# Softmax weights of the whole-key branches scaled by their sums and gates before they are turned, instead of products that spread the factors

## The chip, the cores and the metric

The kernel runs on one core of one Trainium2 chip. The metric is the device time of one execution in microseconds, and the number compared is the median of the runs. The engines of the core are called PE (TensorE, the matrix products), DVE (VectorE), ACT (ScalarE), POOL (GpSimd) and SP (the queue that issues transfers). Each runs its own list of instructions in order and waits on semaphores for the others. PSUM has eight banks of 128 x 512 float32, numbered 0 to 7; PE writes only there.

## The reference

The reference is one step of a two-layer decoder trunk for a prompt of 512 tokens and 8 samples of 4 tokens. The second layer is a sparse-attention layer with 16 query heads in 4 groups, whose output is the gated sum of three branches:

```python
p = _masked_softmax(s, mask)              # selected and window branch: all keys up to the query
o_sel = jnp.einsum('bghqk,bgqkd->bqghd', p, vb)
...
y = (o * g[..., None]) * jax.nn.silu(z)   # g: gate of the branch and head, z: a projection
y = jnp.sum(y, axis=2) @ w_out            # sum over the three branches
```

At this length 8 selected blocks of 64 keys exist and 16 may be taken, so the selected branch sees every key up to the query, and so does the window branch with its window of 512. These two are the whole-key branches. For a query row, its exponentials e, their sum s, its gate g and its values V, what is wanted is (g / s) * (e V) * silu(z).

## The kernel before

The work is a row of stages; the change lies in `stage_keys` (line 2285), the prompt's two whole-key branches with the samples' work woven in. It works on 64 **pairs** of heads, in the order branch v, half of the heads gp, tile i of 128 query rows, head hh. The two heads of a pair are called par 0 and par 1. A pair of tile i sees w = 128 (i + 1) keys: 128, 256, 384 or 512. Four pairs with one (v, gp, i) form a **unit**, of which there are 16.

Each engine has one loop over **steps** n. Text and rows call a step by the number of the pair whose scores it makes. The lists of the engines, written out by hand, are:

- PE in step n (line 2363 on): the scores of pair n into two banks (L2375, L2379); a piece of the samples' work in steps n mod 8 = 0 to 4 (turning sample keys L2388, sample scores L2398 to L2409, turning sample weights L2417, sample values L2429 and L2432); in the even steps below 48 the projection that gives z, one bank of 16 products (L2069, `z_bank`); the **turn** of pair n - 1, which is the transposition of its exponentials P (L2443), two banks; and in step 4u + 6 unit u's spreading products (L2452) and its values product (L2463).
- DVE in step n: the negated row maxima of pair n (L2549); the samples' copies; `keep` of pair n - 1, the copy of the turned P of par 0 out of PSUM (L2353); `gate`, which finishes z in the even steps (L2559, L2561); in step 4u + 5 `weights(u)` (L2574, L2576); in step 4u + 7 `out(u)` (L2582, L2588).
- ACT in step n: the exponentials of pair n, par 0 and then par 1, each with its row sums (L2521); the samples' exponentials; a tanh for z (L2506); `keep` of par 1 (L2351).
- POOL adds the result of `out(u)` to the output rows (L2663).

The factors g / s belong to query rows, which are partitions as long as P is not turned, and are columns in the result of the values product. Before, they are therefore applied at the end: `weights(u)` makes the eight columns rc = g / s of a unit, PE spreads them over a bank by eight products of rc against the identity (32-bit products are two passes, so 16 instructions), and `out(u)` multiplies that bank by z, and the values by the outcome:

```python
m = pe.matmul(b[64 * par:64 * par + 64, 128 * hh:128 * hh + 128],
              rc[:, u % 2, HPG * par + hh:HPG * par + hh + 1].to_broadcast([128, DH]), k.ident[:, :],
              start=True, stop=True)
```

Banks are handed out in turn by `open_bank`, which goes round the first `k.nring` banks, 6 before; PE waits there until the earlier user of the bank is drained. The values product has bank 6 of its own and the spreading products bank 7. `Steps.then` makes an engine wait for its own instruction before it goes on.

Of the kernel before, what the change touches and what calls it, by code (L numbers as in the profile page):

```python
# [8 lines left out]
ALU = mybir.AluOpType  # L9
ACT = mybir.ActivationFunctionType  # L10
# [5 lines left out]
T = 512  # L16
# [14 lines left out]
HPG = H // G  # L31
# [95 lines left out]
def open_at(pe, k, key, bank):  # L127

    n = k.bank_turns[bank]
    if n:  # L130
        pe.wait_ge(k.bank_free[bank], n)
    k.bank_turns[bank] = n + 1
    k.bank_of[key] = (bank, n + 1)
    return k.ps[:, bank], k.bank_full[bank]


def full_bank(eng, k, key):

    bank, n = k.bank_of[key]
    eng.wait_ge(k.bank_full[bank], n)  # L140
    return k.ps[:, bank], k.bank_free[bank]


def drained(eng, k, key):

    bank, n = k.bank_of[key]
    eng.wait_ge(k.bank_free[bank], n)
# [2137 lines left out]
def stage_keys(nc, k, ctx):  # L2285

    def sb(name, shape, dt=F32):  # L2290
        return ctx.enter_context(nc.sbuf_tensor(name, shape, dt))
    TURN = 1
# [1 line left out]
    PT = sb("PT", [128, 2, 2, NT, HPG, 128])  # L2294
    nmx = sb("nmx", [128, 4, 2])
    sm = sb("sm", [128, NT, H])
    rc = sb("rc", [128, 2, 8])
    tmp = sb("tmp", [128, 2, T])
    KTs0 = k.cmp_rows[:, 0:2 * T].rearrange("p (a t) -> p a t", a=2)
    zr = k.cmp_rows[:, 2 * T:3 * T]  # L2300
    sP = k.cmp_rows[:, 3 * T:3 * T + TA]
    sPT = k.arena[:, KD * TA:KD * TA + T + 128]

# [2 lines left out]
    ss = sb("ss", [128, 3])  # L2306
    raw = k.arena[:, (NT + 1) * D:(NT + 1) * D + 4096].rearrange("p (s r x) -> p s r x", s=2, r=4)
    zt = k.masks
    block = ctx.enter_context(nc.Block())
    units = [(v, i, gp) for v in range(2) for gp in range(2) for i in range(NT)]  # L2310
    pairs = [(v, i, gp, hh) for v, i, gp in units for hh in range(HPG)]
# [24 lines left out]
    def unit_at(n, behind):  # L2336

        n -= behind
        return n // HPG if 0 <= n < NP and n % HPG == HPG - 1 else None

    def keep(eng, n, par):
        v, i, gp, hh = pairs[n]
        u = n // HPG
        if hh == 0 and u >= 2:
            bank, c = k.bank_of[("O", u - 2)]
            eng.wait_ge(k.bank_full[bank], c)
        b, free = full_bank(eng, k, ("T", n, par))
        dst = PT[:, u % 2, par, 0:i + 1, hh, :]
        src = b[:, 0:128 * (i + 1)].rearrange("p (j q) -> p j q", q=128)
        if par:  # L2350
            eng.activation(dst, src, ACT.Copy).then_inc(free, 1)  # L2351
        else:
            eng.tensor_copy(dst, src).then_inc(free, 1)  # L2353
# [10 lines left out]
    def _(pe):  # L2364
        z_features(pe, k, 1, 0)
        for n in range(STEPS):
# [70 lines left out]
            if TURN <= n < NP + TURN:  # L2437
                i = pairs[n - TURN][1]
                for par in range(2):
                    drained(pe, k, ("A", n - TURN, par))  # L2440
                    b, full = open_bank(pe, k, ("T", n - TURN, par))
                    for j in range(i + 1):
                        m = pe.transpose(b[:, 128 * j:128 * j + 128], P[:, (n - TURN) % 2, par, 128 * j:128 * j + 128], k.ident[:, :])  # L2443
                    m.then_inc(full, 1)
            u = unit_at(n, TURN + 2)
            if u is not None:
                v, i, gp = units[u]
                pe.wait_ge(k.rc_ready, u + 1)
                b, full = open_at(pe, k, ("Rc", u), 7)
                for hh in range(HPG):  # L2450
                    for par in range(2):
                        m = pe.matmul(b[64 * par:64 * par + 64, 128 * hh:128 * hh + 128],  # L2452
                                      rc[:, u % 2, HPG * par + hh:HPG * par + hh + 1].to_broadcast([128, DH]), k.ident[:, :],
                                      start=True, stop=True)
                m.then_inc(full, 1)
                for hh in range(HPG):
                    for par in range(2):
                        drained(pe, k, ("T", HPG * u + hh, par))
                b, full = open_at(pe, k, ("O", u), 6)
                for j in range(i + 1):  # L2460
                    for par in range(2):
                        g = 2 * gp + par
                        m = pe.matmul(b[64 * par:64 * par + 64, :], k.V[:, v, j, DH * g:DH * g + DH],  # L2463
                                      PT[:, u % 2, par, j, :, :].rearrange("p h q -> p (h q)"), start=j == 0, stop=j == i)
                m.then_inc(full, 1)
# [33 lines left out]
    @block.scalar  # L2499
    def _(act):  # L2500
        def tangent(br, c, m, no):
            if no:
                act.wait_ge(k.gate_done, no)
            b, _ = full_bank(act, k, ("z", br, HPG * c + m % HPG, m // HPG))
            w = 256 + S * (m // HPG)
            act.activation(zt[:, 0:w], b[:, 0:w], ACT.Tanh, scale=0.5).then_inc(k.gate_exp, 1)  # L2506

        for m in range(2 * HPG):
            tangent(1, 0, m, m)
        for n in range(STEPS):  # L2510
            if n < NP:
                v, i, gp, hh = pairs[n]
                w = 128 * (i + 1)
                for par in range(2):
                    act.wait_ge(k.mx_ready, max_no["A", n, par])
                    b, free = full_bank(act, k, ("A", n, par))
                    if n >= 2:
                        bank, c = k.bank_of[("T", n - 2, par)]
                        act.wait_ge(k.bank_full[bank], c)
                    h = head(n, par)  # L2520
                    act.activation(P[:, n % 2, par, 0:w], b[:, 0:w], ACT.Exp, bias=nmx[:, n % 4, par:par + 1],  # L2521
                                   accum_out=sm[:, i, h:h + 1]).then_inc(free, 1)
            q = two(n, SCORES)
            if q is not None:
                act.wait_ge(k.mx_ready, max_no["sA", q])
                if q:
                    bank, c = k.bank_of[("sTn", q - 1)]
                    act.wait_ge(k.bank_full[bank], c)
                    act.wait_ge(k.ss_used, q)
                b, free = full_bank(act, k, ("sA", q))  # L2530
                act.activation(sP[:, 0:T], b[:, :], ACT.Exp, bias=snmx[:, 2:3], accum_out=ss[:, 0:1]).then_inc(free, 1)
                b, free = full_bank(act, k, ("sN", q))
                act.activation(sP[:, T:TA], b[:, 0:S], ACT.Exp, bias=snmx[:, 2:3], accum_out=ss[:, 1:2]).then_inc(free, 1)
            if gates_at(n) is not None:
                tangent(*gates_at(n)[0], 2 * HPG + n // 2)
            if TURN <= n < NP + TURN:
                keep(act, n - TURN, 1)

    @block.vector
    def _(dve):  # L2540
# [22 lines left out]
            dve.sem_inc(free, 1)  # L2563
            dve.sem_inc(k.gate_done, 1)

        def weights(u):
            v, i, gp = units[u]
            for hh in range(HPG):
                for par in range(2):
                    drained(dve, k, ("A", HPG * u + hh, par))  # L2570
            if u >= 2:
                bank, c = k.bank_of[("Rc", u - 2)]
                dve.wait_ge(k.bank_full[bank], c)
            st.then(dve.reciprocal(rc[:, u % 2, :], sm[:, i, 8 * gp:8 * gp + 8]))  # L2574
            g0 = H * (v + 1) + 8 * gp
            dve.tensor_tensor(rc[:, u % 2, :], rc[:, u % 2, :], k.gt[:, i, g0:g0 + 8], ALU.mult).then_inc(k.rc_ready, 1)  # L2576

        def out(u):
            v, i, gp = units[u]
            z_ready(dve, k, v + 1, gp)  # L2580
            b, free = full_bank(dve, k, ("Rc", u))
            st.then(dve.tensor_tensor(zr[:, :].rearrange("p (h q) -> p h q", h=HPG), b.rearrange("p (h q) -> p h q", h=HPG),  # L2582
                                      k.z[:, HPG * gp:HPG * gp + HPG, 128 * i:128 * i + 128], ALU.mult))
            dve.sem_inc(free, 1)
            if u >= 2:
                dve.wait_ge(k.added, u - 1)
            b, free = full_bank(dve, k, ("O", u))
            st.then(dve.tensor_tensor(tmp[:, u % 2, :], b[:, :], zr[:, :], ALU.mult))  # L2588
            dve.sem_inc(free, 1)
            dve.sem_inc(k.o_free, 1)  # L2590

# [5 lines left out]
        for n in range(STEPS + 1):  # L2597
# [46 lines left out]
                keep(dve, n - TURN, 0)  # L2644
            if gates_at(n) is not None:
                gate(*gates_at(n)[0], 2 * HPG + n // 2)
            u = unit_at(n, TURN + 1)
            if u is not None:
                weights(u)
            u = unit_at(n, TURN + 3)  # L2650
            if u is not None:
                out(u)

    @block.gpsimd
    def _(pool):
# [124 lines left out]
def build(nc, a, outs):  # L2780

    k = Ctx()
    with ExitStack() as ctx:
# [3 lines left out]
        def sem(name):  # L2787
            return ctx.enter_context(nc.semaphore(name))
# [96 lines left out]
        k.cs_ready = sem("cs_ready")  # L2885
        k.cr_ready = sem("cr_ready")
        k.rc_ready = sem("rc_ready")
        k.added = sem("added")
        k.os_gated = sem("os_gated")
        k.o_free = sem("o_free")  # L2890
# [130 lines left out]
```

## Time and profile before

| what | us |
|---|---|
| median of 3 runs (1536.88 to 1540.80) | 1539.73 |
| time of the profiled execution | 1538.08 |
| its span, first to last instruction | 1536.40 |
| first scores of `stage_keys` (step 0) | 1153.8 |
| first scores of step 48, from which no z is left to make | 1399.3 |
| end of the last values product | 1468.3 |

All times of rows are counted from the start of the span. In a timeline row the columns are the start, the length of the merged group, the engine, the line, the operation with output and inputs, and the number of instructions; in brackets stand the idle time before it and who ended that. In a row of groups the busy time and the mean length in ns follow the bar. The stretch from 1153.8 to 1468.3 is where the change acts.

### The profile page before, as it was taken

How to read it: one execution, taken by the hardware profiler on the slowest of the kernel's cores; microseconds unless marked ns; L12 is line 12 of the kernel's file. 1: busy time of each engine (PE TensorE's matmuls, PEld its weight loads, DVE VectorE, ACT ScalarE, POOL GpSimd, SP SyncE). 2: the span in 40 equal slices, each digit the busy share in tenths (PEclk: the TensorE clock that was granted, in tenths of full speed). 3: DMA queues.
4: the chain of work that ended last, by engine and by line, in shares of the span. 5: the costliest groups of instructions: out<-in, count | busy, mean ns of one | idle time of the engine just before them, and what ended most of it. 6: DMA issues, size and time to landing. Idle time of an engine off the chain costs nothing. (4 is left out here: it accounts for less than half of the span.)

```text
span 1536.4 us, 24936 instructions
## 1 busy us (share of the span) xinstructions
PE 1408.2 (92%) x9613; PEld 1025.1 (67%) x9613; DVE 715.0 (47%) x1415; ACT 487.3 (32%) x1139; POOL 183.8 (12%) x231
## 2 busy tenths in 40 slices
PE   4899899999987799997979999999999999999877
PEld 4899645464632798775757999886675555555555
DVE  4676446675756532536523231014134445455646
ACT  5232525242421422426312321221103333233433
POOL 5231141313120100000100210100000000010010
PEclk9899999999998899998989999988999999999988
DMA  7330336768686432223423350030223213131321
GB/s 211 137 137 28 89 125 217 262 205 269 209 278 230 155 107 80 103 99 128 139 84 117 103 168 1 6 110 2 96 81 103 64 46 128 40 97 53 99 76 59
DMA packets 93835, 182.07 MB, mean 119 GB/s; under 512 B 10855, under 2 KB 24835, under 8 KB 92515
## 3 DMA queue, kind: packets, MB, share of 16 engines
q1 hardware_dynamic: 90998, 164.88, 32.5%
q0 software_dynamic: 2720, 15.60, 3.1%
q8 instruction: 78, 1.28, 0.4%
q14 instruction: 39, 0.32, 0.1%
HBM read 133.82 MB, written 54.95 MB: 123 GB/s over the span
## 5 line engine op out<-in xcount | busy, mean ns | idle before, releaser
L2069 PE MATMUL ps<-xnT,wring 128*64 128x256 f32 (+1 forms) x1536 | 183.7, 397 | 1.3 <-PEq L2772 1.3
L2069 PEld LDWEIGHTS ps<-xnT,wring 128*64 128x64 f32 x1536 | 111.9, 138 | 64.1 <-issue 6.0
L1011 DVE SCALAR_TENSOR_TENSOR wring<-wring,nbw,ps 128x512 f32<-128x512 f32 x128 | 86.9, 741 | 60.2 <-PE ps L662 60.1
L2521 ACT ACTIVATE P<-ps,nmx 128x128 f32<-128x128 f32 (+3 forms) x128 | 66.3, 523 | 122.7 <-DVE nmx L2549 122.7
L405 PE MATMUL ps<-xuh,wuh 128*128 128x256 f32 (+1 forms) x256 | 79.1, 309 | 11.5 <-DVE wring_low L352 10.8
L1406 PE MATMUL ps<-wh,xl 128*128 128x512 f32 x224 | 89.2, 398 | 0.0
L2549 DVE TENSOR_REDUCE nmx<-ps 128x1 f32<-128x128 f32 (+3 forms) x128 | 56.8, 486 | 63.7 <-PE ps L2379 57.6
L1227 PE MATMUL ps<-xh,wh 128*128 128x256 f32 (+1 forms) x256 | 75.0, 293 | 7.1 <-DVE xl L1273 7.0
L406 PE MATMUL ps<-xul,wuh 128*128 128x256 f32 (+1 forms) x256 | 77.6, 303 | 0.0
L407 PE MATMUL ps<-xuh,wring_low 128*128 128x256 f32 (+1 forms) x256 | 77.4, 302 | 0.0
L1228 PE MATMUL ps<-xl,wh 128*128 128x256 f32 (+1 forms) x256 | 74.3, 290 | 0.0
L1229 PE MATMUL ps<-xh,wl 128*128 128x256 f32 (+1 forms) x256 | 73.9, 289 | 0.0
L1829 PE MATMUL ps<-cRh,cwh 128*128 128x384 f32 x192 | 67.1, 349 | 0.4 <-DVE cwl L1912 0.4
L1616 DVE TENSOR_TENSOR cRl<-ps,cRh 128x512 fp32r<-128x512 f32 x36 | 23.2, 686 | 94.9 <-ACT cRh L1609 94.9
L1831 PE MATMUL ps<-cRh,cwl 128*128 128x384 f32 x192 | 65.1, 339 | 0.0
L1830 PE MATMUL ps<-cRl,cwh 128*128 128x384 f32 x192 | 65.1, 339 | 0.0
L2375 PE MATMUL ps<-KT,Qp 64*128 64x128 f32 (+3 forms) x256 | 52.3, 483 | 13.0 <-ACT P L2521 13.0
L2353 DVE COPY PT<-ps 128x128 f32<-128x128 f32 (+3 forms) x64 | 30.9, 483 | 66.4 <-PE ps L2443 65.7
L1359 DVE TENSOR_TENSOR wring_low<-wring,wh 128x512 fp32r<-128x512 f32 x64 | 40.9, 682 | 43.7 <-PE ps L1370 42.9
L1993 PE MATMUL ps<-xnT,wring 128*128 128x256 f32 (+1 forms) x256 | 58.9, 393 | 2.2 <-PEq L2989 2.2
L405 PEld LDWEIGHTS ps<-xuh,wuh 128*128 128x128 f32 x256 | 52.5, 205 | 11.9 <-issue 5.9
L2663 POOL TENSOR_TENSOR arena<-arena,tmp 128x512 f32<-128x512 f32 x16 | 20.3, 1268 | 318.0 <-DVEq L2590 318.0
(484 smaller groups left out, 3053.4 us busy)
## 6 DMA issues: line engine op xcount, KB each, us to landing
wring<-in_state_C_dram SPq DMA_DIRECT2D x64, 512.0 KB, 5.1
out_dram<-wring SPq DMA_DIRECT2D x64, 512.0 KB, 5.3
wring<-in_a_w_up_dram SPq DMA_DIRECT2D x8, 2048.0 KB, 8.0
wring<-in_b_w_in_dram SPq DMA_DIRECT2D x8, 2048.0 KB, 8.8
wring<-in_a_w_down_dram SPq DMA_DIRECT2D x4, 2048.0 KB, 8.8
craw<-in_cache_kv_dram SPq DMA_DIRECT2D x64, 128.0 KB
arena<-in_cache_kv_dram SPq DMA_DIRECT2D x32, 256.0 KB, 3.8
arena<-in_cache_win_dram SPq DMA_DIRECT2D x8, 1024.0 KB, 6.2
```

The costliest lines, as they stand in the source:

```text
L405: pe.matmul(b[:, 0:t1 - t0], w_hi, x_hi, start=kt == 0, stop=False)
L406: pe.matmul(b[:, 0:t1 - t0], w_hi, x_lo, start=False, stop=False)
L407: m = pe.matmul(b[:, 0:t1 - t0], w_lo, x_hi, start=False, stop=kt == KD - 1)
L1011: dve.scalar_tensor_tensor(out=c, in0=c, scalar=nbws[:, h % 2, 2 * S + s:2 * S + s + 1], in1=b[:, :], op0=ALU.mult, op1=ALU.add).then_inc( ...
L1227: pe.matmul(out, w_hi, x_hi, start=kt == 0, stop=False)
L1228: pe.matmul(out, w_hi, x_lo, start=False, stop=False)
L1229: m = pe.matmul(out, w_lo, x_hi, start=False, stop=kt == KD - 1)
L1406: m = pe.matmul(b, x_lo, w_hi, start=False, stop=last and kt == KD - 1)
L1829: pe.matmul(b[:, 0:CROW], w_hi, r_hi, start=j == 0, stop=False)
L1830: pe.matmul(b[:, 0:CROW], w_hi, r_lo, start=False, stop=False)
L2069: m = pe.matmul(b[64 * par:64 * par + 64, 0:t1 - t0], w[:, kt, x:x + DH], k.xnT[:, kt, t0:t1], start=kt == 0, stop=kt == KD - 1)
L2521: act.activation(P[:, n % 2, par, 0:w], b[:, 0:w], ACT.Exp, bias=nmx[:, n % 4, par:par + 1], accum_out=sm[:, i, h:h + 1]).then_inc(free, 1)
```

## The change

Pair n's exponentials are multiplied by g / s in place, before they are turned: par 0 by DVE and par 1 by ACT, in step n, as the last thing either does in that step. The spreading products go, and with them `weights(u)`, the bank they used and the first half of `out(u)`. The values product moves to bank 7 and the ring gets bank 6, so that it has 7 banks. PE's turn of a pair waits for the scaled rows instead of the exponentials.

```diff
-    rc = sb("rc", [128, 2, 8])
+    rc = sb("rc", [128, 2, 2])
...
+    k.nring = 7
...
                 for par in range(2):
-                    drained(pe, k, ("A", n - TURN, par))
+                    pe.wait_ge(k.scaled_act if par else k.scaled_dve, n - TURN + 1)
                     b, full = open_bank(pe, k, ("T", n - TURN, par))
...
-                pe.wait_ge(k.rc_ready, u + 1)
-                b, full = open_at(pe, k, ("Rc", u), 7)
-                for hh in range(HPG):
-                    for par in range(2):
-                        m = pe.matmul(b[64 * par:64 * par + 64, 128 * hh:128 * hh + 128],
-                                      rc[:, u % 2, HPG * par + hh:HPG * par + hh + 1].to_broadcast([128, DH]), k.ident[:, :],
-                                      start=True, stop=True)
-                m.then_inc(full, 1)
...
-                b, full = open_at(pe, k, ("O", u), 6)
+                b, full = open_at(pe, k, ("O", u), 7)
...
                 keep(act, n - TURN, 1)
+            if n < NP:
+                act.wait_ge(k.rc_ready, n + 1)
+                rows = P[:, n % 2, 1, 0:w]
+                act.activation(rows, rows, ACT.Copy, scale=rc[:, n % 2, 1:2]).then_inc(k.scaled_act, 1)
...
-        def weights(u):
...
+        def scale(n):
+            v, i, gp, hh = pairs[n]
+            for par in range(2):
+                drained(dve, k, ("A", n, par))
+            if n >= 2:
+                dve.wait_ge(k.scaled_act, n - 1)
+            h0, g0 = 8 * gp + hh, H * (v + 1) + 8 * gp + hh
+            r = rc[:, n % 2, :]
+            st.then(dve.reciprocal(r, sm[:, i, h0:h0 + HPG + 1:HPG]))
+            st.then(dve.tensor_tensor(r, r, k.gt[:, i, g0:g0 + HPG + 1:HPG], ALU.mult))
+            dve.sem_inc(k.rc_ready, 1)
+            rows = P[:, n % 2, 0, 0:128 * (i + 1)]
+            dve.tensor_scalar(rows, rows, rc[:, n % 2, 0:1], None, ALU.mult).then_inc(k.scaled_dve, 1)

         def out(u):
             v, i, gp = units[u]
             z_ready(dve, k, v + 1, gp)
-            b, free = full_bank(dve, k, ("Rc", u))
-            st.then(dve.tensor_tensor(zr[:, :].rearrange("p (h q) -> p h q", h=HPG), b.rearrange("p (h q) -> p h q", h=HPG),
-                                      k.z[:, HPG * gp:HPG * gp + HPG, 128 * i:128 * i + 128], ALU.mult))
-            dve.sem_inc(free, 1)
             if u >= 2:
                 dve.wait_ge(k.added, u - 1)
             b, free = full_bank(dve, k, ("O", u))
-            st.then(dve.tensor_tensor(tmp[:, u % 2, :], b[:, :], zr[:, :], ALU.mult))
+            st.then(dve.tensor_tensor(tmp[:, u % 2, :].rearrange("p (h q) -> p h q", h=HPG), b.rearrange("p (h q) -> p h q", h=HPG),
+                                      k.z[:, HPG * gp:HPG * gp + HPG, 128 * i:128 * i + 128], ALU.mult))
...
-            u = unit_at(n, TURN + 1)
-            if u is not None:
-                weights(u)
             u = unit_at(n, TURN + 3)
             if u is not None:
                 out(u)
+            if n < NP:
+                scale(n)
```

The two semaphores `scaled_dve` and `scaled_act` are new.

## Rows read from the trace of the kernel before

**Rows 1.** The page's busy time of each engine, its share and its instructions.
```profile
PE 1408.2 (92%) x9613; PEld 1025.1 (67%) x9613; DVE 715.0 (47%) x1415; ACT 487.3 (32%) x1139; POOL 183.8 (12%) x231
```

**Rows 2.** Windows: stretch, length, busy of PE, PEld, DVE, ACT, POOL, granted clock, DMA.
```profile
1153.80:1399.30 245.50, 238.88 (x2202) 139.35 (x2200) 118.01 (x297) 87.00 (x285) 14.61 (x11) 1.00 0.26 80
1399.30:1468.30 69.00, 59.30 (x511) 33.78 (x510) 41.28 (x96) 27.76 (x94) 6.32 (x5) 0.95 0.26 66
```

**Rows 3.** Timeline of PE: spreading and values products of units 0 and 15.
```profile
1182.91 1.09 PE L2452 MATMUL ps<-ident,rc 128*64 128x128 f32 x16
1183.84 1.03 PE L2463 MATMUL ps<-PT,V 128*64 128x512 f32 x4
...
1462.34 1.98 PE L2452 MATMUL ps<-ident,rc 128*64 128x128 f32 x16 [2.14 <-DVE rc L2576]
1464.11 4.17 PE L2463 MATMUL ps<-PT,V 128*64 128x512 f32 x16
```

**Rows 4.** Timeline of PE: z of step 4, turn of pair 3, scores, turn of pair 4.
```profile
1172.60 3.67 PE L2069 MATMUL ps<-xnT,wring 128*64 128x256 f32 x32
1176.21 0.44 PE L2443 MATMUL ps<-ident,P 128*128 128x128 f32 x2
1176.58 0.70 PE L2375 MATMUL ps<-KT,Qp 64*128 64x256 f32 x4
...
1177.33 0.61 PE L2443 MATMUL ps<-ident,P 128*128 128x128 f32 x4
```

**Rows 5.** Timeline of DVE: the same time.
```profile
1176.58 0.29 DVE L2353 COPY PT<-ps 128x128 f32<-128x128 f32 x1 [3.38 <-PE ps L2443]
1176.80 0.42 DVE L2561 SCALAR_TENSOR_TENSOR z<-masks,ps 128x256 f32<-128x256 f32 x1
1177.54 0.76 DVE L2549 TENSOR_REDUCE nmx<-ps 128x1 f32<-128x256 f32 x2 [0.32 <-PE ps L2379]
...
1178.77 0.17 DVE L2576 TENSOR_TENSOR rc<-rc,gt 128x8 f32<-128x8 f32 x1
```

**Rows 6.** Groups of DVE, shapes apart: scalings of float32 rows in SBUF.
```profile
L1167 DVE TENSOR_SCALAR arena<-arena,mv,rr 128x512 f32<-128x512 f32 x16 | 7.7, 544 | 0.1
...
L300 DVE TENSOR_SCALAR xt<-xt,rstd 128x1024 f32<-128x1024 f32 x4 | 3.0, 753 | 0.1
```

**Rows 7.** Groups of ACT, shapes apart: SBUF rows with one operand per partition.
```profile
L958 ACT ACTIVATE wring<-nb,cols 128x384 f32<-128x384 f32 x4 | 2.4, 598 | 0.0
...
L958 ACT ACTIVATE wring<-nb,cols 128x128 f32<-128x128 f32 x4 | 1.5, 386 | 0.0
```

**Rows 8.** Waits of PE, steps 0 to 47, then from 48: total, times, longest.
```profile
PE ps L2375 <- ACT P L2521: 6.4, 11, 0.7
...
PE ps L2375 <- ACT P L2521: 6.6, 8, 2.0
```

**Rows 9.** Timeline of DVE and ACT: maxima and exponentials of pair 61, 512 keys.
```profile
1449.41 1.29 DVE L2549 TENSOR_REDUCE nmx<-ps 128x1 f32<-128x512 f32 x2 [0.24 <-PE ps L2379]
...
1450.13 0.69 ACT L2521 ACTIVATE P<-ps,nmx 128x512 f32<-128x512 f32 x1 [1.15 <-DVE nmx L2549]
...
1451.38 0.20 ACT L2521 ACTIVATION_READ_ACCUMULATOR P<-ps,nmx 128x1 f32 x1
```

**Rows 10.** Timeline of POOL and DVE near the end: the add and the factors.
```profile
1461.00 1.26 POOL L2663 TENSOR_TENSOR arena<-arena,tmp 128x512 f32<-128x512 f32 x1 [13.32 <-DVEq L2590]
...
1461.55 0.19 DVE L2574 RECIPROCAL rc<-sm 128x8 f32<-128x8 f32 x1
1461.78 0.51 DVE L2576 TENSOR_TENSOR rc<-rc,gt 128x8 f32<-128x8 f32 x1
```

**Rows 11.** Timeline of PE: scores of step 63, and the last turn.
```profile
1455.99 1.13 PE L2375 MATMUL ps<-KT,Qp 64*128 64x512 f32 x4
...
1458.88 1.32 PE L2443 MATMUL ps<-ident,P 128*128 128x128 f32 x8 [0.66 <-ACT P L2521]
```

**Rows 12.** A window of 1 us near the end, columns as in rows 2.
```profile
1462.00:1463.00 1.00, 0.66 (x6) 0.66 (x8) 0.29 (x1) 0.00 (x0) 0.27 (x1) 0.50 0.00 0
```

More of the change, by code:

```diff
@@ L2296, in stage_keys @@
     sm = sb("sm", [128, NT, H])
-    rc = sb("rc", [128, 2, 8])
+    rc = sb("rc", [128, 2, 2])
     tmp = sb("tmp", [128, 2, T])
     KTs0 = k.cmp_rows[:, 0:2 * T].rearrange("p (a t) -> p a t", a=2)
-    zr = k.cmp_rows[:, 2 * T:3 * T]
     sP = k.cmp_rows[:, 3 * T:3 * T + TA]
@@ L2564, in gate @@
             dve.sem_inc(k.gate_done, 1)
-        def weights(u):
[L2567 to L2576, printed above, removed]
+        def scale(n):
[11 more added lines that the diff above has]
+            dve.tensor_scalar(rows, rows, rc[:, n % 2, 0:1], None, ALU.mult).then_inc(k.scaled_dve, 1)
         def out(u):
@@ L2887, in build @@
         k.rc_ready = sem("rc_ready")
+        k.scaled_dve = sem("scaled_dve")
+        k.scaled_act = sem("scaled_act")
         k.added = sem("added")
```

## The prediction

> **What bounds the kernel now.** I read the page's table of engines first: PE is busy 92% of the span, DVE 47%, ACT 32% [rows 1]. A share over the whole span hides stages, so the windows come next. Steps 0 to 47 of the stage take 245.5 us with PE busy 238.9: PE's own list is the bound. Steps 48 on take 69.0 with PE busy 59.3: there the loop between PE, DVE and ACT decides in part [rows 2]. Two prices follow. In steps 0 to 47 PE time taken away is gained unless a wait takes its place; a microsecond on DVE or ACT costs nothing while PE has other work. From step 48 the length of the loop counts.
>
> **What goes.** The spreading products: from their start to that of the values product behind them pass 0.93 us [rows 3]. Units 0 to 10 do this in the first 48 steps: 11 x 0.93 = 10.2 us. Units 11 to 15 do it later, unit 15 at the end of a wait of 2.14 us for the factors and in 1.77 us [rows 3]. The first half of `out(u)` goes from DVE, 16 times, and the pair of small operations per unit.
>
> **What comes, on DVE.** For each of the 64 pairs a reciprocal, a product of two columns and a scaling of w columns. The reciprocal starts 0.23 ahead of the product [rows 10], which takes 0.17 [rows 5]; with some 0.18 for the signal to ACT (an estimate: the gap from the end of `gate`, 1177.22, to the next maximum, 0.32 with two signals [rows 5], less one signal) the scaling starts 0.57 after the reciprocal. The trace scales rows in SBUF in 0.544 us at 512 columns with two column operands and in 0.753 at 1024 with one [rows 6]. From the pair the slope is 0.21 per 512 columns at least; half a 1024 is 0.377, the lower bound for 512, and 0.544 the upper. I take 0.49, near the upper, for it has the same width, and 0.42, 0.35 and 0.29 for 384, 256 and 128.
>
> **On ACT.** A copy scaled by one column per row, in place. The nearest rows with one operand per partition are 0.386 at 128 and 0.598 at 384 [rows 7], which on one line gives 0.70 at 512. ACT begins when DVE does and ends 0.1 to 0.2 later, while PE still turns par 0: no cost.
>
> **The new wait.** The turn of pair n - 1 waits for the scaled rows. On DVE scaling n stands behind `keep` of pair n - 1, `gate` and `out`, and `keep` needs the turn of pair n - 1. So from one turn to the next there is now a loop over DVE, and behind the scaling on DVE are queued the next maxima, for which ACT and through it PE's banks wait. Three kinds of steps have to be told apart.
>
> *Even steps below 48.* Between the scores and the turn PE makes z for 3.6 us [rows 4] or more. The scaling of the odd pair before is ready by then, even behind `out`. Cost nothing; were the z products not there, it would be the cost of the last kind below.
>
> *Odd steps below 48.* The turn of pair n - 1 has only the scores of pair n ahead of it. In step 5 before: turn of pair 3 at 1176.21, scores at 1176.58, turn of pair 4 at 1177.33 [rows 4]. After: `keep` starts 0.37 after the turn [rows 4, 5], `gate` ends at 1177.22 [rows 5], 0.35 later the reciprocal, 0.57 the scaling, 0.35 its length at 256 columns, 0.1 the signal: 1178.6. The turn is 1.27 us late. With 512 columns DVE's pieces grow by some 0.5 and PE's turn and scores by some 0.6 (an estimate, by the columns): 1.1. These are steps n mod 8 = 5, three of each width: 3 x 1.27 + 3 x 1.1 = 7.1 us. In steps n mod 8 = 1 a turn of sample keys stands between, some 1.0 us, and leaves 0.2 to 0.7 by width, and the copies behind the maxima then hold the sample scores as long: six, together 2.7 (an estimate by the same sum). In steps n mod 4 = 3 the values product stands between: only the three where that product is shortest, 1.03 [rows 3], lose 0.3 each, 0.9.
>
> *The ring.* PE waits 6.4 us in 11 places for exponentials that hold a bank [rows 8]. With seven banks the order of opening gives: scores of steps n mod 8 = 4 wait for par 0 of the pair before instead of par 1, some 0.6 earlier (half of the 1.45 in rows 9 and less at fewer keys), in five places of six. But the first of the six, step 3, comes 0.55 later, having no values product to cover the scaling. Net gain some 2.0.
>
> Sum of steps 0 to 47: -10.2 + 7.1 + 2.7 + 0.9 - 2.0 = -1.5 us.
>
> *From step 48.* No z covers the scaling, so pairs follow at the length of the loop: at 512 columns 0.72 from the first maximum to the first exponential, 1.45 to the end of the second with its sums [rows 9], 0.1 signal, 0.57, 0.49: 3.3 us, against at most 2.4 that PE needs for scores (1.13) and turn (1.32) [rows 11]. A loop of four pairs is lengthened further by the add on POOL. Row first: while POOL added from 1461.00 to 1462.26, the product of the factors took 0.51 instead of 0.17 and ended at 1462.29, as POOL did; the reciprocal in the same time took its 0.19 [rows 10]. In the new order `out(u)` sets off that add some 0.3 us before the product of the same step, so the product waits some 1.0 us, 15 times; eleven of them lie below step 48, under z.
>
> The Trainium skill, page "SBUF — State Buffer", section "SBUF: two separate sides", says the same of this pair of ports: a DVE operation with two SBUF inputs, or in a 2-port mode, and a GpSimd operation exclude each other for a whole instruction. By the rule a one-input reciprocal in SBUF might be held too, and then its 0.22 would come after the add: the sum would be 0.2 more at each of the four places that count, 0.9 in all. The row has it run beside the add, and I keep to the row.
>
> Walked through with these lengths, units 11 to 13 give back what they save (0.9 each) and step 60 begins 0.3 late. The loops of pairs 60 to 62 put the scores of step 63, at 1455.99 before [rows 11], 2.5 late. The last turn then waits for maxima, exponentials, `out(14)`, the add and the scaling: 6.15 us behind these scores where it was 2.89 [rows 11], so 5.75 late in all. From there to the values product it needs 1.75 us (turn and copy) where it was 5.23 with the wait and the products [rows 3, 11]: 2.3 late. PE is then idle for some 4 us before the last turn, and behind 2.14 us of idling [rows 3] the granted clock before fell to 0.50, its 1.2 GHz level, for the products that followed [rows 12]; I add 0.5 for a slower turn. From step 48: +2.8 us.
>
> Sum: -1.5 + 2.8 = +1.3 us. On the profiled execution's 1538.08 that is 1539.4; that execution lies 1.65 below the median shown, so I say 1541 for the median. A measurement of this kernel can tell 0.3%, 4.6 us, from no change; +1.3 is inside it.
>
> **Rivals.** *Covered after all, faster.* The turns of odd steps come late by half of what I have (the scaling at its lower bound, 0.377 for 512, and signals of 0.1), and the loops from step 48 cost nothing net. For it: all the added time is on engines 47% and 32% busy [rows 1]. Against: they are in one chain with PE, not beside it. Time: -10.2 + 5.4 - 2.0 = -6.8, or 1533.
>
> *The clock, slower.* From step 48 PE stands idle 1 to 2 us in each pair, and a clock of 0.50 makes its products twice as long. Before, one such idle time sufficed near the end [rows 12]; the mean there was 0.95 [rows 2]. It decides if the clock falls four times more, each holding 2 us of products through some 4 us: +8 on +1.3, 1549. Against: a PE that waits has slack to be slow in, and waits of 2.0 us stand in the stretch before [rows 8] with that mean.
>
> *The loop holds everywhere, slower.* If the scaling of par 0 also waits for the add, or ACT's comes 0.5 late, the odd steps below 48 lose 0.5 more in 12 places: +6 on +1.3, 1547.
>
> That the change does not do what it says is no rival: the products stand in PE's list and leave it, and the waits are in the list that stays.
>
> **How the numbers follow.** The forecast, some 1536 to 1545, gets 0.5; covered after all 0.2; the clock 0.2; the loop everywhere 0.1. Range: 1533 to 1549, from the first rival to the second, which also holds the bounds of the scaling (64 x 0.1 either way, a third of it on the path: 2 us). Faster by over 0.3% is the first rival, 0.2; slower is the second and the third, 0.3; 0.5 remains within. Forecasts of both signs stand near each other: alone, the likeliest has 1536 to 1545.
>
> **What the profile after would show.** Right: no row of spreading products; PE idle before the turn, ended by the scaled rows of DVE, 1.0 to 1.3 us in steps 5, 13, 21, 29, 37, 45 and 1 to 2 us in most steps from 48; the product of the factors at up to 1.2 us where the add runs; steps 0 to 47 some 1.5 us shorter than 245.5, the rest of the stage 2 to 3 longer than 69.0. Wrong: turns in odd steps that do not wait; a stage end that moves by over 4.6 us; a granted clock of 0.5 in several stretches behind step 48.

## The result and the profile after

The kernel got slower by a little: 1544.67 us (median of 20 runs, 1539.93 to 1548.68) against 1539.76 (20 runs of the kernel before, 1535.92 to 1544.85). The ratio is 1.0032 with a 95% interval of 1.0021 to 1.0043, so +4.9 us, 3.2 to 6.6. The forecast was +1.3, 1541 in a range of 1533 to 1549: the time lies in the range, and +1.3 lies below this interval.

The profiled execution took 1542.45 us, span 1540.7, against 1538.08. First the engines, from the page, to be read beside [rows 1]:

```profile
PE 1400.4 (91%) x9357; PEld 1014.2 (66%) x9357; DVE 752.4 (49%) x1559; ACT 523.8 (34%) x1203; POOL 187.7 (12%) x231
```

256 PE instructions are gone and DVE and ACT have 37 us more each. Then the windows, columns as in [rows 2]: steps 0 to 47, from step 48 to the last values product, that product, and the rest of the span.

```profile
1154.70:1400.40 245.70, 233.72 (x2024) 130.39 (x2022) 147.56 (x406) 113.03 (x332) 14.62 (x11) 0.99 0.26 80
1400.40:1470.50 70.10, 54.24 (x417) 30.52 (x416) 50.02 (x131) 37.65 (x111) 6.32 (x5) 0.90 0.25 65
1470.50:1475.50 5.00, 5.00 (x16) 1.52 (x16) 0.00 (x0) 0.00 (x0) 0.00 (x0) 0.72 0.00 0
1475.50:1540.70 65.20, 50.85 (x256) 38.88 (x256) 35.61 (x55) 25.21 (x48) 9.17 (x2) 0.93 0.23 79
```

Before, cut at the same places, the end was:

```profile
1464.10:1468.30 4.20, 4.18 (x19) 1.18 (x16) 0.69 (x1) 0.00 (x0) 0.00 (x0) 0.86 0.00 0
1468.30:1536.40 68.10, 53.69 (x256) 40.10 (x256) 37.34 (x55) 25.20 (x48) 3.18 (x2) 0.88 0.21 76
```

From landmarks in the two timelines: steps 0 to 47 take 245.67 us (before 245.46); from step 48 to the start of the last values product 70.06 (64.83); that product 5.02 (4.17); the rest of the span is 2.9 shorter, its clock 0.93 instead of 0.88; and step 0 starts 0.93 later, in stages that the change does not touch. 0.93 + 0.21 + 5.23 + 0.85 - 2.85 = 4.37, the difference of the spans. So what is lost on balance is lost behind step 48. The waits and the clock there are the suspects.

The waits of PE, steps 0 to 47, then from step 48 (total, times, longest):

```profile
PE ps L2444 <- DVE P L2575: 7.8, 11, 1.3
PE ps L2376 <- ACT P L2514: 2.7, 9, 0.4
...
PE ps L2444 <- DVE P L2575: 13.9, 9, 3.9
PE ps L2456 <- ACT PT L2352: 0.9, 1, 0.9
PE ps L2376 <- ACT P L2514: 0.8, 2, 0.6
```

The banks' waits of [rows 8], 6.4 and 6.6, shrank to 2.7 and 0.8, and waits for DVE's scaled rows (L2575) stand in their place. The first of the kind that the prediction walked through is in step 5. PE, then DVE:

```profile
1178.73 0.70 PE L2376 MATMUL ps<-KT,Qp 64*128 64x256 f32 x4
1179.37 0.28 PE L2380 MATMUL ps<-causb,identb 128*128 128x128 bf16 x2
1181.00 0.66 PE L2444 MATMUL ps<-ident,P 128*128 128x128 f32 x4 [1.34 <-DVE P L2575]
```

```profile
1178.96 0.42 DVE L2558 SCALAR_TENSOR_TENSOR z<-masks,ps 128x256 f32<-128x256 f32 x1
...
1180.08 0.17 DVE L2571 RECIPROCAL rc<-sm 128x2 f32<-128x2 f32 x1 [0.70 <-DVE z L2558]
1180.28 0.16 DVE L2572 TENSOR_TENSOR rc<-rc,gt 128x2 f32<-128x2 f32 x1
1180.59 0.35 DVE L2575 TENSOR_SCALAR P<-P,rc 128x256 f32<-128x256 f32 x1 [0.15 <-DVE rc L2572]
```

The turn starts 2.27 us after the scores where it was 0.75 [rows 4], so it is 1.52 late (forecast 1.27); for 1.34 of that PE stands idle. In steps 13, 21, 29, 37 and 45 PE stands idle for 0.81, 1.00, 0.81, 0.99 and 0.81 us. The scaling took the 0.35 that was forecast.

The end of the stage, on PE, DVE and POOL:

```profile
1461.55 1.13 PE L2376 MATMUL ps<-KT,Qp 64*128 64x512 f32 x4
...
1467.63 1.97 PE L2444 MATMUL ps<-ident,P 128*128 128x128 f32 x8 [3.85 <-DVE P L2575]
...
1470.48 5.02 PE L2456 MATMUL ps<-PT,V 128*64 128x512 f32 x16 [0.88 <-ACT PT L2352]
```

```profile
1464.68 0.68 DVE L2583 TENSOR_TENSOR tmp<-ps,z 128x512 f32<-128x512 f32 x1
1465.70 0.17 DVE L2571 RECIPROCAL rc<-sm 128x2 f32<-128x2 f32 x1 [0.34 <-DVE tmp L2583]
1465.90 1.03 DVE L2572 TENSOR_TENSOR rc<-rc,gt 128x2 f32<-128x2 f32 x1
1467.09 0.49 DVE L2575 TENSOR_SCALAR P<-P,rc 128x512 f32<-128x512 f32 x1
```

```profile
1465.65 1.26 POOL L2658 TENSOR_TENSOR arena<-arena,tmp 128x512 f32<-128x512 f32 x1 [15.21 <-DVEq L2586]
```

The last scores start 5.56 us later than in [rows 11], 4.63 without the 0.93 from upstream. Then PE waits for 3.85 us: the product of the two factors took 1.03 us, because it began inside the add, and ended with it. The turn behind the wait took 1.97 us where 1.32 stood in [rows 11], and the values product 5.02 where 4.17 stood in [rows 3]. Both begin in a stretch of half clock (the last of the rows that follow). Between step 0 and the end of the last values product five stretches of some 3 to 7 us stand below full clock; one microsecond out of each:

```profile
1388.00:1389.00 1.00, 1.00 (x4) 0.00 (x0) 0.53 (x3) 0.78 (x2) 0.00 (x0) 0.50 0.00 0
...
1406.00:1407.00 1.00, 1.00 (x8) 0.78 (x7) 0.82 (x4) 0.53 (x2) 0.00 (x0) 0.50 0.00 0
...
1427.00:1428.00 1.00, 1.00 (x4) 0.00 (x0) 0.68 (x3) 0.73 (x2) 0.00 (x0) 0.50 1.06 225
...
1437.00:1438.00 1.00, 1.00 (x7) 1.00 (x6) 1.00 (x3) 0.83 (x3) 0.00 (x0) 0.50 0.08 20
...
1468.00:1469.00 1.00, 1.00 (x7) 1.00 (x6) 0.22 (x1) 0.00 (x0) 0.00 (x0) 0.50 0.00 0
```

The kernel before has two such stretches there, at 1420 to 1424 and 1461 to 1465. PE is busy all through these microseconds, at 1.2 GHz.

### The profile page after: what moved, and what is told of

It is laid out like the page before. It is cut to its first block and busy times, and to the rows that moved or that the text cites. A ratio compares the mean times of both kernels' runs of the same rounds, so it can differ in the third digit from the quotient of the medians.

```text
span 1540.7 us, 24664 instructions
## 1 busy us (share of the span) xinstructions
PE 1400.4 (91%) x9357; PEld 1014.2 (66%) x9357; DVE 752.4 (49%) x1559; ACT 523.8 (34%) x1203; POOL 187.7 (12%) x231
## 5 line engine op out<-in xcount | busy, mean ns | idle before, releaser
L2444 PE MATMUL ps<-ident,P 128*128 128x128 f32 x320 | 50.5, 291 | 22.0 <-DVE P L2575 21.8
L2444 PEld LDWEIGHTS ps<-ident,P 128*128 128x128 f32 x320 | 36.2, 146 | 36.7 <-DVE P L2575 27.0
```

## The experiments

Three theories stood. **Loop**: the scaling lengthens the circle from turn to turn over DVE, and PE waits for it. **Add**: POOL's add holds up DVE's work on the factors. **Clock**: the waits lower PE's clock, and the products after them run slow. All ratios are to the kernel before, from five rounds. In the table, the stretches are of the profiled execution, in us, and "tail" runs from the start of step 48 to the start of the last values product (O); "clock" is the tail's granted clock.

| kernel | median | ratio, 95% interval | steps 0-47 | tail | clock | O |
|---|---|---|---|---|---|---|
| before | 1539.76 | 1 | 245.46 | 64.83 | 0.96 | 4.17 |
| after | 1544.67 | 1.0032 (1.0021-1.0043) | 245.67 | 70.06 | 0.90 | 5.02 |
| e1_no_scale | 1515.97 | 0.9839 (0.9818-0.9860) | 231.72 | 52.51 | 1.00 | 3.65 |
| e2_out_last | 1541.38 | 1.0007 (0.9993-1.0021) | 245.37 | 66.79 | 0.89 | 4.97 |
| e3_scale_first | 1534.58 | 0.9945 (0.9924-0.9966) | 233.28 | 69.11 | 0.89 | 6.61 |
| e4_fill | 1541.94 | 1.0004 (0.9995-1.0013) | 245.69 | 66.75 | 1.00 | 3.66 |
| e5_add_late | 1536.25 | 0.9980 (0.9967-0.9993) | 245.34 | 63.11 | 0.97 | 5.11 |
| e6_first_late | 1525.48 | 0.9913 (0.9897-0.9930) | 231.24 | 64.87 | 0.93 | 6.13 |
| e7_first_late_fill | 1522.26 | 0.9886 (0.9870-0.9903) | 231.24 | 62.85 | 1.00 | 3.65 |
| e8_six_banks | 1547.73 | 1.0057 (1.0036-1.0079) | 251.04 | 70.81 | 0.90 | 5.24 |
| e9_three_recip | 1529.12 | 0.9920 (0.9899-0.9941) | 231.45 | 67.04 | 1.00 | 3.65 |
| e10_before_fill | 1537.86 | 0.9984 (0.9971-0.9998) | 245.46 | 63.98 | 0.97 | 3.60 |

**e1: the price of the scaling.** The factors' sums and both scalings are left out, and the turn waits for the exponentials again; the output lacks g / s.

```diff
-                    pe.wait_ge(k.scaled_act if par else k.scaled_dve, n - TURN + 1)
+                    drained(pe, k, ("A", n - TURN, par))
...
-            if n < NP:
-                scale(n)
```

> The scaling of the exponentials is left out altogether (reciprocal, product and both scalings; the turn waits for the exponentials again), so the output lacks the factors g / s. What is left is the gain side of the change: no spreading products, one operation less in out, seven banks. Loop theory (the scaling stands in the chain between a turn and the next and costs all that the products gave): steps 0 to 47 take 245.5 - 10.2 - 2 = 233 us, the stretch from step 48 to the last values product 58 to 60, in all 15 to 18 us under before, ratio about 0.989. Clock theory (the loss comes from TensorE's granted clock, because a PE that is less full falls to 1.2 GHz): the clock behind step 48 stays at 0.90 or below here too, and the gain is under 12 us.

Measured: 0.9839, 24.8 us below before, 29.7 below after. Both stretches of the stage shrink:

```profile
1152.40:1384.10 231.70, 228.49 (x2024) 129.70 (x2022) 108.17 (x265) 86.85 (x285) 14.64 (x11) 1.00 0.28 85
1384.10:1436.60 52.50, 48.20 (x416) 26.48 (x414) 35.40 (x80) 27.76 (x94) 6.01 (x5) 1.00 0.33 86
```

So the change without its scaling (no spreading products, a shorter `out`, one bank more) is worth 24.8 us, and the scaling takes 29.7 back. In steps 0 to 47 PE's busy time falls from 238.88 [rows 2] to 228.49, the 10.4 of the products, and its idle time from 6.6 to 3.2, mostly waits for exponentials that hold a bank. In the tail 12.3 go: the products of five units, the wait of 2.14 for the factors [rows 3], and most of the banks' 6.6 [rows 8]. Nothing falls to half clock there. Both sides of the sum are larger than any theory had, and the expectation of the loop theory, 15 to 18, was too low too.

**e2: scaling ahead of `out`.** On DVE, `scale(n)` is moved ahead of `out(u)`, so the add starts behind the scaling.

```diff
+            if n < NP:
+                scale(n)
             u = unit_at(n, TURN + 3)
             if u is not None:
                 out(u)
-            if n < NP:
-                scale(n)
```

> In DVE's list the scaling of a pair comes ahead of out, so that POOL's add no longer starts just before the product of the factors. Loop theory: no product of the factors over 0.2 us in steps 4u + 7; PE's wait before the last turn falls from 3.85 to about 2 us; the stretch from step 48 to the last values product from 70.1 to about 66; steps 0 to 47 as before within 1; in all 3 to 5 us less than after, ratio to before about 1.000. Clock theory: the same waits become shorter but the clock keeps falling in that stretch; under 2 us less than after.

Measured: 1.0007, 3.9 us less than after, though the two intervals touch at 1.0021. No product of the factors is held any more (none over 0.164 us), and the wait before the last turn falls from 3.85 to 2.4. The tail is 3.3 shorter; its clock is no better (0.89). A scaling behind `out` and the add is dear, but it is not all of the loss.

**e3: scaling first below step 48.** In the steps that make z, DVE scales ahead of `keep` and `gate`, and ACT ahead of its tanh; behind step 48 as after.

```diff
+            if n < NP and gates_at(n) is not None:
+                scale(n)
             if TURN <= n < NP + TURN:
                 keep(dve, n - TURN, 0)
...
-            if n < NP:
+            if n < NP and gates_at(n) is None:
                 scale(n)
```

> In the even steps below 48 DVE and ACT scale the pair as soon as its exponentials are there, ahead of keep, gate and the tanh, while PE makes z. Loop theory: the waits for scaled rows in steps 0 to 47 go from 7.8 us in 11 places to under 1; steps 0 to 47 take 236 to 238 us instead of 245.7; the stretch behind is unchanged; in all 7 to 9 us less than after, ratio to before about 0.998. Clock theory: steps 0 to 47 lose only the one stretch at half clock, 1.7 us; in all 2 us less than after.

Measured: 0.9945, 13.4 us less than after, more than the 7 to 9 that were expected. Steps 0 to 47, and their waits:

```profile
1160.60:1393.90 233.30, 228.91 (x2026) 129.86 (x2024) 147.87 (x406) 110.96 (x332) 14.63 (x11) 1.00 0.28 84
```

```profile
PE ps L2376 <- ACT P L2514: 3.0, 9, 0.7
...
PE ps L2444 <- DVEq L2564: 0.3, 1, 0.3
```

DVE does the same 148 us of work, and the turn's waits are gone but for 0.3: 12.4 us come back, more than their 7.8, for a late turn costs more than the wait before it (see below), and the stretch of half clock in step 46 is gone too. It is the place in the list that costs, not the work: with the scaling first, `keep` and `gate` wait instead, and z covers them.

**e4: PE kept busy in its waits.** Products of the identity, that nobody reads, stand in PE's list ahead of the wait for par 0 in eleven steps from 48, 3 to 14 of them (`FILL`), in the bank that the turn then overwrites.

```diff
+                    for j in range(idle):
+                        pe.matmul(b[:, 0:128], k.ident[:, :], k.ident[:, :], start=True, stop=True)
+                    if idle:
+                        pe.wait_ge(k.scaled_dve, n - TURN + 1)
```

> Where PE waits for scaled rows in steps 48 to 64, it makes 3 to 14 products of the identity with itself into the bank of the turn, which the turn overwrites (0.2 us each, fewer than the wait holds). Clock theory: the granted clock from step 48 to the last values product goes from 0.90 to 0.97 or more, the last values product takes 3.6 us instead of 5.0, and the time falls by 3 to 5 us against after. Loop theory: the clock may stay up, but the loop over DVE and ACT has the same length; the time changes by under 1.5 us.

Measured: 1.0004, 4.3 us less than after, with intervals apart. From step 48, and the last values product:

```profile
1398.00:1464.80 66.80, 60.92 (x519) 38.56 (x519) 49.84 (x131) 37.42 (x111) 6.34 (x5) 1.00 0.26 68
1464.80:1468.40 3.60, 3.60 (x16) 1.20 (x16) 0.00 (x0) 0.00 (x0) 0.00 (x0) 1.00 0.00 0
```

The loop is as it was, DVE and ACT do the same, PE does 51 products more (102 instructions), and the tail is 3.3 shorter and the last product 1.4. The clock theory holds for this share.

**e5: the add later.** Only the signal that lets POOL add is moved, from the end of `out(u)` to behind `scale(n)`.

```diff
-            dve.sem_inc(k.o_free, 1)
...
             if n < NP:
                 scale(n)
+            if u is not None:
+                dve.sem_inc(k.o_free, 1)
```

> out stays ahead of the scaling in DVE's list, and only the signal that sets off POOL's add is given behind the scaling. If POOL's add beside the factors is what made the loop longer (port theory): products of the factors 0.16 us everywhere and scalings without the 1.1 us ones, PE's wait before the last turn 3.85 to 2.9, the stretch from step 48 to the last values product 70.1 to 67 or less, and in all about as much as with out behind the scaling, 3 to 4 us less than after. If it was out's own 1.0 us ahead of the scaling (order theory): under 1.5 us less than after.

Measured: 0.9980, 8 us less than after, twice what was expected. Of the traces' difference 7 us lie in the tail; steps 0 to 47 stay at 245.34. The product of the factors over the stage (least, median, largest ns), after and then e5:

```profile
L2572 DVE TENSOR_TENSOR rc<-rc,gt x64: 160/161/1048, 1161.4 to 1465.9; 128x2 f32<-128x2 f32 x64
```

```profile
L2572 DVE TENSOR_TENSOR rc<-rc,gt x64: 160/161/163, 1160.8 to 1459.8; 128x2 f32<-128x2 f32 x64
...
1399.50:1462.60 63.10, 50.56 (x415) 27.32 (x415) 46.42 (x131) 37.38 (x111) 6.75 (x5) 0.97 0.27 72
...
PE ps L2444 <- DVE P L2575: 9.3, 7, 2.9
```

In after, each of the five adds from step 48 held one of DVE's pieces by 0.8 to 0.9 us: four times the product, once the scaling. In e5 DVE's busy time there falls from 50.02 to 46.42, PE's waits from 13.9 to 9.3, and the clock rises from 0.90 to 0.97. One moved signal is worth more than the whole loss. e2 frees the product from the add too and gives 3.9, with the clock at 0.89. What e5 has beyond that may be clock; why the clock holds better in e5 than in e2 is not shown.

**e6: e3 and e5 together.**

> The scaling first in the even steps below 48, and the signal to POOL behind the scaling. The two act on different stretches, so the gains should add: 10 + 3 us less than after, ratio to before about 0.992 (0.990 to 0.995). If the clock decides in the stretch from step 48, the second gain stays out: 0.9945 as with the first alone.

Measured: 0.9913. By the ratios e3 gave 13.4 us against after and e5 8.0; both together give 18.3. The first 48 steps are at 231.24, as in e1, with every scaling done. What was left is behind step 48, with the clock at 0.93.

**e7: e6 with the filling of e4**, in nine steps and fewer products.

> The kernel of the run before with products of the identity in PE's waits from step 48 (fewer than the waits hold). Clock theory: granted clock 0.97 or more from step 48 to the last values product, 3 to 5 us less than without the fill, ratio to before about 0.989. Loop theory: within 1.5 us of the run without the fill.

Measured: 0.9886, 1522.26 us, 17.6 below before: faster than both kernels. Clock 1.00 in the whole stage, last values product 3.65. The filling is worth 4.2 us by the ratios, though the intervals of e6 and e7 overlap a little.

**e8: six banks again.** `k.nring = 6`, the freed bank left unused.

> After with the ring of 6 banks as before (bank 6 stands idle). The seventh bank was credited with 2 us in steps 0 to 47. If so: waits of the scores for exponentials go from 3.5 us in 11 places to 6 to 9, steps 0 to 47 take 247 to 249 us, in all 2 to 5 us more than after. If the bank matters little: within 1.5 us of after.

Measured: 1.0057, 3.9 us more than after. Steps 0 to 47 are 5.4 longer than after, by the waits for exponentials (7.9 instead of 2.7):

```profile
PE ps L2444 <- DVE P L2575: 8.0, 11, 1.3
PE ps L2376 <- ACT P L2514: 7.9, 11, 0.9
```

The seventh bank is part of the gain, beside the products, and it is worth more than the 2 us that it was credited with.

**e9: the loop made longer.** e7 with two more reciprocals of the two columns in each pair, which change nothing in the result, since the second undoes the first.

> The best kernel so far (scaling first, late signal, fill) with two more reciprocals per pair, each the inverse of the one before, so that the factor stays the same; 0.19 us each, 0.38 for a pair, 24 us of DVE over the 64 pairs. Loop theory: in steps 0 to 47 they cost nothing (within 1 us), since PE is the bound there; from step 48 they stand in the loop and cost 0.38 for each pair that PE waits for, 8 to 13 of 16, so 3 to 5 us, and the ratio to before goes from 0.9886 to about 0.991. If DVE time as such counted, 24 us more; if the loop did not bind, nothing.

Measured: 0.9920, 0.0034 or 5.2 us more than e7.

The stretches of e7, then of e9:

```profile
1157.10:1388.30 231.20, 228.51 (x2024) 129.77 (x2022) 139.42 (x406) 112.24 (x332) 15.31 (x11) 1.00 0.27 85
1388.30:1451.20 62.90, 57.18 (x489) 34.99 (x489) 46.27 (x131) 37.42 (x111) 6.76 (x5) 1.00 0.28 72
...
1159.60:1391.00 231.40, 228.53 (x2024) 129.73 (x2022) 154.21 (x500) 110.27 (x332) 15.38 (x11) 1.00 0.28 85
1391.00:1458.10 67.10, 57.48 (x489) 35.06 (x489) 51.76 (x165) 37.44 (x111) 6.76 (x5) 1.00 0.26 68
```

15 us more work on DVE cost 0.2 us in steps 0 to 47; 5.5 us more cost 4.2 behind step 48, at the same clock of 1.00. That is the loop theory by itself: behind step 48 a microsecond on DVE costs some three quarters of a microsecond, below it costs nothing once it stands in the right place.

**e10: the kernel before with filling.** Eight products of the identity in PE's wait for the factors of unit 15.

> A control: the kernel before with eight products of the identity with itself in PE's one long wait at the end, for the factors of unit 15, overwritten by the spreading products. Clock theory: the spreading products take 0.92 us instead of 1.77 and the last values product 3.6 instead of 4.17, so 1 to 2 us less than before (0.999). If filling helped in itself, by as much as in the kernel after, 4 us.

Measured: 0.9984, 2.5 us less than before.

```profile
1464.69 1.09 PE L2457 MATMUL ps<-ident,rc 128*64 128x128 f32 x16 [0.36 <-DVE rc L2581]
1465.61 3.60 PE L2468 MATMUL ps<-PT,V 128*64 128x512 f32 x16
```

The 1.98 and 4.17 of [rows 3] become 1.09 and 3.60. So the clock took its share from the kernel before too, and e7 owes part of its lead to filling that before can have as well: against e10, e7 is still 15 us faster, by the ratios.

## Why the prediction was right or wrong

**Right: the places and the prices on DVE.** The waits came in the steps that it named, 1.34 and 0.81 to 1.00 us, and even steps below 48 paid nothing for the scaling. The scalings took 0.29, 0.35, 0.42 and 0.49 us where POOL ran nothing beside them, as forecast, and ACT's took 0.40 to 0.72 (forecast 0.39 to 0.70).

**Steps 0 to 47: the late turns right, the ring and the clock not.** Forecast -1.5, measured +0.2. The removal was right: 10.4 of PE's busy time in e1 against 10.2. So were the late turns. From the scores of a step to its turn, steps n mod 8 = 5 lose 6.8 us against before (forecast 7.1), steps n mod 8 = 1 lose 2.7 (2.7), steps 7, 23 and 39 lose 0.4 (0.9), and step 3 loses 0.75 (0.55, inside the term of the ring): 10.6 in all. PE's waits for scaled rows show only 7.8 of it, because a turn that need not wait starts inside the product ahead of it, and one that waits does not. In e1 step 5 reads so, to be held against the rows of after further up:

```profile
1175.61 0.28 PE L2380 MATMUL ps<-causb,identb 128*128 128x128 bf16 x2
1175.73 0.61 PE L2444 MATMUL ps<-ident,P 128*128 128x128 f32 x4
```

So PE also looks busier. Of the 5.2 us between 233.72 and e1's 228.49, 3.2 are 15 late turns with some 0.2 each, and 1.6 are one stretch of half clock in step 46, where the scores take 1.81 us (1.13 in e1) and z 4.90 (4.10):

```profile
1387.61 1.81 PE L2376 MATMUL ps<-KT,Qp 64*128 64x512 f32 x4
...
1389.68 4.90 PE L2069 MATMUL ps<-xnT,wring 128*64 128x288 f32 x32
```

The same stretch is there in e2, e4 and e5, and the prediction had no clock term below step 48. The ring was too small: the waits for banks shrink by 3.7 (6.4 to 2.7), and by e8 the seventh bank is worth 5.4, where the term had 2.0 net. These two misses go opposite ways, so that the sum came near by luck. What is left of the difference is in the 15 late turns, which are 0.05 longer each, and in the scores of steps 26 and 42, which wait 0.4 us each.

**Behind step 48: the step that failed is the clock, "0.5 for a slower turn".** The walk-through can be held against the traces place by place. Counted from the first scores of step 48, each place comes later than in before by (us):

| place | forecast | after | e4, clock 1.00 | e5, add late |
|---|---|---|---|---|
| scores of step 60 | 0.3 | 1.97 | -0.48 | -2.16 |
| scores of step 63 | 2.5 | 4.42 | 1.98 | -0.68 |
| last turn | 5.75 | 7.61 | 5.18 | 1.54 |
| last values product | 2.3 | 5.23 | 1.92 | -1.71 |

The scores of step 60 in before, after and e4:

```profile
1444.31 1.13 PE L2375 MATMUL ps<-KT,Qp 64*128 64x512 f32 x4 [0.74 <-ACT P L2521]
...
1447.42 1.13 PE L2376 MATMUL ps<-KT,Qp 64*128 64x512 f32 x4 [0.18 <-ACT P L2514]
...
1442.56 1.13 PE L2377 MATMUL ps<-KT,Qp 64*128 64x512 f32 x4 [0.18 <-ACT P L2521]
```

From step 48 on, e4 is after without its half clock, with the same loop and the same adds, and there the walk-through comes out within 0.8 us at every place. So its net for the loop and the add was right, and what was missing is the clock: it takes 3.3 us up to the last values product and 1.4 in it (e4 against after; 4.3 by the ratios), where the prediction put 0.5, in the last turn alone.

That the net was right is luck in part, for it is an offset of two larger numbers.

- *What is given.* With "0.9 each" for units 11 to 13 and the 3.5 saved between the last turn and the last values product (5.23 to 1.75) the prediction had 6.2 us of gain here. e1 shows 12.3: the banks' waits, 6.6 in [rows 8], had been left out.
- *What is taken.* To end 2.3 late it had 8.5 us for the loop and the adds. From e1's 12.3 early to e4's 1.92 late it is 14.2, at full clock in both.
- *The add.* The mechanism was right, 1.03 us where "some 1.0" was forecast, at four of the five adds. At the fifth the product slipped in ahead and the scaling was held instead, 1.09 us for 0.29. The prediction gave it no price apart from the loop; with the clock that goes along with these delays, the order of signal and scaling cost 8 us (e5).

The loop behind step 48 itself was forecast as a mechanism, and e9 shows it alone. Over the whole kernel 24.8 us were given and 29.7 taken; the prediction's terms come to 18.4 given (10.2, 2.0 and the 6.2) and, with its +1.3, to 19.7 taken.

**The rivals.** *Covered after all* needed turns late by half of the forecast; they were late by the whole. *The clock* was real: five low stretches against two, where it asked for four more, and about half of its 8 us by e4. *The loop everywhere* asked for 6 us more in the odd steps below 48; they lost what was forecast, for the adds there hold factors whose turn stands in an even step, behind z.

The Trainium skill, page "SBUF — State Buffer", section "SBUF: two separate sides", has DVE operations with two SBUF inputs or in a 2-port mode exclude GpSimd's for a whole instruction. The rows agree for the product, which has two inputs in SBUF (1.03 us, ending with the add). The scaling has one and a column of factors, and was held as well (1.09); whether it ran in a 2-port mode no row shows. The reciprocal of two columns, which the prediction's other sum had held too, ran in 0.17 beside the add, and the choice to go by the row was right.

## What to carry to other kernels

Moving work from the engine that is the bound to idle ones paid here only once it no longer came between two pieces of the bound's own list: ask for each place what the bound engine does meanwhile, and put the moved work where it still has something ahead (here ahead of `keep` and `gate`: 13 us). Where no such cover is left, the circle from turn to turn counts, so sign off work for GpSimd behind what is urgent on VectorE (8 us here), and see whether TensorE's waits cost clock as well: a few products in them that nobody reads show it (4 us here). When a change gives and takes, measure the two sides by themselves, for a small sum can hide two large ones.

## What the runs showed of the hardware

A scaling with one input of rows from SBUF and a column of factors was held by GpSimd's add, while a two-column reciprocal was not, at any of the 14 adds that it ran beside in after. The two rows of after that show the scaling:

```profile
1419.28 1.26 POOL L2658 TENSOR_TENSOR arena<-arena,tmp 128x512 f32<-128x512 f32 x1 [15.65 <-DVEq L2586]
```

```profile
1419.53 1.09 DVE L2575 TENSOR_SCALAR P<-P,rc 128x128 f32<-128x128 f32 x1
```

The scatter between executions goes with the clock: over the 20 runs of after, time and mean granted clock correlate at -0.90, some 8 us per 0.01 of clock, with 1546 to 1549 us at 0.946 and 1540 to 1541 at 0.954 to 0.955. Part of it lies in stages that no change here touches: in the twelve traces step 0 starts at 1152.3 to 1160.6 us. So a median taken over few runs says little about differences of 0.3%, and the stretches of the table are read from one execution each. Not tried was one division in place of reciprocal and product, which would shorten the loop by one operation.
